# Scale and shift of the normalised rows: from VectorE, beside the first units of a phase, to GpSimd, right behind the transposes

**Trace summary.** One profiled execution on the slowest core, in us unless ns is written; L12 is line 12 of the kernel. 1 busy time (PEld: TensorE's weight loads), 2 busy tenths in 40 slices (PEclk: granted clock), 3 DMA queues, 4 the chain that ended last, 5 costly groups with the idle time before them and its releaser, 6 DMA issues.

```text
span 1016.8 us, 17137 instructions
## 1 busy us (share of the span) xinstructions
PE 993.0 (98%) x6947; PEld 915.3 (90%) x6947; DVE 627.9 (62%) x809; ACT 462.4 (45%) x598; POOL 38.9 (4%) x52
## 2 busy tenths in 40 slices
PE   9999999999999999999999999999999999999997
PEld 8999999988897899999998879899999889899986
DVE  3855455577786785545458477785776664555554
ACT  2543434344565434343434446564654454444442
POOL 2000001000002000000001000000000000000000
PEclk9999999999999999999999999999999999999999
DMA  8566666537642376555542754544565535556541
GB/s 286 184 229 197 199 224 202 200 124 218 173 150 91 117 249 194 177 192 180 189 153 65 214 158 125 156 135 125 167 206 180 193 125 175 198 170 202 169 161 42
DMA packets 142169, 175.26 MB, mean 172 GB/s; under 512 B 7089, under 2 KB 121178, under 8 KB 142118
## 3 DMA queue, kind: packets, MB, share of 16 engines
q1 hardware_dynamic: 138592, 165.50, 51.1%
q0 software_dynamic: 2560, 8.69, 2.6%
q10 hardware_dynamic: 966, 0.35, 0.1%
HBM read 173.43 MB, written 1.09 MB: 172 GB/s over the span
## 4 chain that ended last, share of the span: by engine, by line
PE 85%; DVE 6%; issue 4%; ACT 3%; POOL 1%; DVEq 0%; POOLq 0%; ACTq 0%
PE bank L478 84%; DVE w_lo L919 1%; DVE x_lo L1301 1%; ACT x_hi L949 1%; DVE arena L1290 1%; ACT w_hi L911 1%; PE bank L681 1%; ACT arena L941 1%; POOL rstd L1821 1%; DVE x_rows L1341 1%; DVE stats L1267 0%; POOL rstd L1768 0%; PE bank L581 0%; DVE x_rows L1728 0%; DVE x_rows L1355 0%
## 5 line engine op out<-in xcount | busy, mean ns | idle before, releaser
L919 DVE TENSOR_TENSOR w_lo<-raw,w_hi 128x2048 fp32r<-128x2048 f32 (+1 forms) x156 | 351.5, 2257 | 159.7 <-ACT w_hi L911 159.6
L478 PE MATMUL bank<-x_hi,w_hi 128*128 128x256 f32 x1520 | 432.6, 285 | 5.1 <-DVE x_lo L1301 2.2
L478 PE MATMUL bank<-x_hi,w_lo 128*128 128x256 f32 x1520 | 429.8, 283 | 0.0
L478 PE MATMUL bank<-x_lo,w_hi 128*128 128x256 f32 x1520 | 429.8, 283 | 0.0
L911 ACT ACTIVATE w_hi<-raw 128x2048 fp32r<-128x2048 f32 (+1 forms) x157 | 294.8, 1880 | 104.6 <-PE bank L478 95.0
L478 PEld LDWEIGHTS bank<-x_hi,w_hi 128*128 128x128 f32 x1520 | 290.3, 191 | 13.5 <-issue 8.0
L478 PEld LDWEIGHTS bank<-x_lo,w_hi 128*128 128x128 f32 x1520 | 290.4, 191 | 1.8
L478 PEld LDWEIGHTS bank<-x_hi,w_lo 128*128 128x128 f32 x1520 | 290.4, 191 | 0.2
L478 PE MATMUL bank<-w_hi,arena_r 128*128 128x512 f32 x608 | 174.2, 396 | 0.1
L478 PEld LDWEIGHTS bank<-w_hi,arena_r 128*128 128x128 f32 x608 | 112.1, 189 | 23.8 <-issue 0.5
L478 PE MATMUL bank<-w_lo,arena_r 128*128 128x512 f32 x304 | 96.7, 393 | 0.0
(11 more groups left out here) (150 smaller groups left out, 759.1 us busy)
## 6 DMA issues: line engine op xcount, KB each, us to landing
raw<-w_up SPq DMA_DIRECT2D x76, 512.0 KB, 4.6
raw<-w_down SPq DMA_DIRECT2D x76, 512.0 KB, 4.2
raw<-w_in SPq DMA_DIRECT2D x60, 512.0 KB, 4.5
raw<-w_gate SPq DMA_DIRECT2D x44, 512.0 KB, 4.8
raw<-w_qkv SPq DMA_DIRECT2D x24, 512.0 KB, 4.6
raw<-w_o SPq DMA_DIRECT2D x16, 512.0 KB, 4.2
table<-bias_vectors POOLq DMA_DIRECT2D x12, 256.0 KB, 4.8
raw<-w_pa SPq DMA_DIRECT2D x4, 512.0 KB, 4.4
```

Source lines behind the costliest of these rows:

```text
L478: return nc.tensor.matmul(*a, skip_group_check=True, **k)
L919: last = nc.vector.tensor_tensor(o, i, h.bitcast(F32), ALU.subtract)
```

**Old kernel.**

| | before |
|---|---|
| time, median of 3 | 1018.74 us (1018.58 to 1019.49) |
| profiled execution, its own time | 1018.74 us |
| span of the profile | 1016.8 us |
| TensorE (PE) busy | 993.0 us, 98%, 6947 matmuls |
| TensorE weight loads (PEld) busy | 915.3 us, 90% |
| VectorE (DVE) busy | 627.9 us, 62%, 809 instructions |
| ScalarE (ACT) busy | 462.4 us, 45% |
| GpSimd (POOL) busy | 38.9 us, 4%, 52 instructions |
| chain that ended last, by engine | PE 85%, DVE 6%, issue 4%, ACT 3%, POOL 1% |

**Task.**

```python
def _layernorm(x, g, b):
    mu = jnp.mean(x, axis=-1, keepdims=True)
    var = jnp.mean(jnp.square(x - mu), axis=-1, keepdims=True)
    return (x - mu) * lax.rsqrt(var + LN_EPS) * g + b

def first_block(x, ...):
    for i in range(2):
        h = _multiscale_pool(x, ...) if i == 0 else _diff_attention(x, ...)
        x = _layernorm(ALPHA * x + h, ln_mix_g[i], ln_mix_b[i])
        x = _layernorm(ALPHA * x + _swiglu(x, w_gate[i], w_up[i], w_down[i]), ln_ffn_g[i], ln_ffn_b[i])
    return x
```

**Patch.**

`v_natural` and its calls on VectorE are removed. GpSimd runs `natural` instead, in its program behind the two roots of the same layernorm: it waits for the last transpose and for `gb`, multiplies both row tiles, waits for itself, adds to both, waits for itself, and increments `nat_ready` once. The counts of the waits on `nat_ready` follow. Renaming `BACKWARDS` to `BACK` changes nothing.

```diff
-        def v_natural(eng, link, ev, loaded, i):
-
-            eng.wait_ge(n_turned, 4 * ev + 4)
-            eng.wait_ge(gb_in, loaded)
-            link(V.tensor_tensor(x[:, i, :], x[:, i, :], gb[:, 0, :], ALU.mult))
-            V.tensor_tensor(x[:, i, :], x[:, i, :], gb[:, 1, :], ALU.add).then_inc(nat_ready, 1)
...
         def v_ln_phase(eng, link, ev, phase, unit, nat, g, b, layer):
 
-            eng.wait_ge(nat_ready, 2 * nat)
+            eng.wait_ge(nat_ready, nat)
...
             v_split(eng, u0 + 3)
-            natural(0)
             hidden(0, u0 + 1)
             low(0)
-            natural(1)
             with eng.Fori(1, NCH - 1) as i:
...
-            v_ffn(eng, 0, lambda i: v_natural(eng, link, 0, 48, i))
+            v_ffn(eng, 0)
             v_ln_phase(eng, link, 1, 0, U_V - 1, 1, "ln_ffn_g", "ln_ffn_b", 0)
             for j in range(4):
                 v_split(eng, U_V + j + 2)
-                if j in (1, 2):
-                    v_natural(eng, link, 1, 80, j - 1)
...
-            v_ffn(eng, 1, lambda i: v_natural(eng, link, 3, 112, i))
-
-            eng.wait_ge(nat_ready, 6)
+            v_ffn(eng, 1)
+
+            eng.wait_ge(nat_ready, 3)
...
-            def used(n):
-
-                eng.wait_ge(nat_ready, 2 * n)
-
+            def natural(ev, loaded):
+
+                eng.wait_ge(n_turned, 4 * ev + 4)
+                eng.wait_ge(gb_in, loaded)
+                for i in range(NT):
+                    last = G.tensor_tensor(x[:, i, :], x[:, i, :], gb[:, 0, :], ALU.mult)
+                last.then_inc(nat_link, 1)
+                nat[0] += 1
+                eng.wait_ge(nat_link, 2 * nat[0] - 1)
+                for i in range(NT):
+                    last = G.tensor_tensor(x[:, i, :], x[:, i, :], gb[:, 1, :], ALU.add)
+                last.then_inc(nat_link, 1)
+                eng.wait_ge(nat_link, 2 * nat[0])
+                eng.sem_inc(nat_ready, 1)
+
+            nat = [0]
...
             ln_roots()
-            used(1)
+            natural(0, 48)
             load_gb(("ln_ffn_g", 0), ("ln_ffn_b", 0))
...
             ln_roots()
-            used(2)
+            natural(1, 80)
             load_gb(("ln_mix_g", 1), ("ln_mix_b", 1))
...
             ln_roots()
-            used(3)
+            natural(3, 112)
             load_gb(("ln_ffn_g", 1), ("ln_ffn_b", 1))
```

More of the change, by code:

```diff
@@ L308, in build @@
         nat_ready = sem("nat_ready")
+        nat_link = sem("nat_link")
         v_copied = sem("v_copied")
@@ L1250, in build @@
         TABLE_COLS = (slice(P, SEQ), slice(0, SEQ))
-        BACKWARDS = (slice(P - 1, None, -1), slice(SEQ - 1, None, -1))
+        BACK = (slice(P - 1, None, -1), slice(SEQ - 1, None, -1))
         var_count = [0]
@@ L1369, in v_rms_rows, with v_ffn @@
                                 ALU.mult).then_inc(n_ready, 1)
-        def v_ffn(eng, f, natural):
+        def v_ffn(eng, f):
             u0 = U_FFN[f]
@@ L1455, in v_logits @@
                     src = logit[:, m, c] if a >= A_DSA else bank[2 * (a % 2) + m][:, c]
-                    last = V.tensor_tensor_reduce(logit[:, m, c], src, table[:, slot, BACKWARDS[i]], -SM, 3e38,
+                    last = V.tensor_tensor_reduce(logit[:, m, c], src, table[:, slot, BACK[i]], -SM, 3e38,
                                                   ALU.add, ALU.min, nmax[:, m, i:i + 1])
```

**Effect.** Slower: a run takes 1.4% more time than it did.

| | before | after |
|---|---|---|
| time, median | 1018.84 us (4 runs) | 1033.58 us (1032.63 to 1035.05, 4 runs) |
| ratio, 95% interval | | 1.0145 (1.0133 to 1.0157): slower |
| profiled execution, its own time | 1018.74 us | 1032.62 us |
| span | 1016.8 us | 1030.8 us |
| DVE busy | 627.9 us | 626.7 us |

VectorE (DVE) lost twelve passes worth 14.7 us and is busy for only 1.2 us less: what stayed on it became longer. The groups of the page after show where. Columns: busy, mean ns of one | idle time of the engine before them, and what ended most of it.

The account below looks back on a forecast made before the run. TensorE was taken to bound the kernel, busy for 993.0 of 1016.8 us. Three turns at 2.5 us added 7.5 us, against nothing gained, to 1018.7 us: 1026 us forecast, range 1018.6 to 1032.

Parts of the forecast that it names:

- the freed VectorE time buys nothing: Around the old normalisation passes: taking 12 passes, 14.7 us in all, off VectorE gains nothing, as TensorE hardly waits there.
- two-input SBUF passes of the two engines exclude each other: Behind the three turns: each x_lo or w_lo that finds a GpSimd pass running waits up to 2.3 us.
- a GpSimd pass takes 2.3 us: Each moved pass of 1024 columns, estimated from 4.54 us for 2048 columns; 9.1 us per normalisation.
- each turn costs 2.5 us: Two passes met on the path per turn at half a pass each; 2.5 us for three turns, +7.5 us.
- The case of 4 to 5 us: Cost of one turn if the first w_lo is late as well as the two passes met on the path.
- the sum: Per turn: two passes met at half a pass each, 2.3 us; with first w_lo late, 4 to 5 us.
- The other side: At the meetings VectorE wins and GpSimd alone waits, so time stays 1018.7 us; chance of within 0.2% was 0.16.

**Why the prediction had the direction right and the size wrong.**

The prediction was 1026 us, 7.5 us slower, in a range up to 1032 us. The measured time was 1033.58 us, 14.7 us slower, ratio 1.0145 (1.0133 to 1.0157). A turn, below, is the stretch between two phases in which TensorE transposes the normalised rows and VectorE subtracts to get the low parts of the rows (`x_lo`) and of the first weights (`w_lo`).

Main cause: the moved GpSimd passes and VectorE's subtractions of two SBUF tiles don't run at the same time, the later one waits for the end of the other's instruction, and the new place of the GpSimd passes lays them over the subtractions that TensorE waits for in three turns between phases. The turns cost 3.4, 4.0 and 4.3 us, 11.7 us of the 14.0 by which the span grew, and a fall of TensorE's clock behind the second another 1.6. With the same GpSimd passes started a few units later, where TensorE has work in hand, the kernel took 1019.82 us against 1019.74 for the kernel before.

- **That the freed VectorE time buys nothing: right.** The prediction read it from TensorE being busy for 40.00 and 39.95 of 40 us around the old passes. With the passes left out on both engines the kernel took 1019.97 us against 1019.74.
- **That two-input SBUF passes of the two engines exclude each other: right.** It had been read from one pair of rows, a GpSimd root that took 1.67 us by itself and 3.62 us behind a `w_lo`. The longest `x_lo` pass took 2.87 us, a usual 0.69 us and nearly one GpSimd pass of 2.4 to 2.8 us, while VectorE's passes over a PSUM tile stayed at 1.36 us for four. By the Trainium skill (SBUF — State Buffer, "Summary: rules for kernel authors"), where VectorE has two SBUF inputs and GpSimd reads SBUF, the second one to issue fully blocks until the first finishes. The trace agrees, with these 2.87 us. With each GpSimd pass cut into four the loss fell from 14.7 us to 3.7 us (1023.44 against 1019.74). Two inputs aren't the whole of it: with the GpSimd passes started later, two small VectorE passes over a single SBUF tile together took 2.41 us instead of 0.24, beside one of them.
- **That a GpSimd pass takes 2.3 us: close.** It was scaled from one pass of 4.54 us for twice the columns. The pass took 2.40 us alone and 2.35 to 2.85 us in the turns.
- **That each turn costs 2.5 us: the step that failed.** The prediction counted two meetings at half a pass each, 2.3 us, named 4 to 5 us for the case that the first `w_lo` is late too, and then took a value near the lower one without saying why. Three or four of VectorE's passes met a GpSimd pass in each turn. GpSimd has four passes in a row, and one of them started even between two `x_lo` passes that stand back to back, so the second of the pair waited for almost all of it. In the second turn the additions to VectorE's passes were 2.87 us on the pair of `x_lo` (4.16 instead of 1.29), 0.14 us on the next, 1.11 us on `w_lo` (3.40 instead of 2.29): 4.1 us, and TensorE went on 4.0 us later. In the first turn the four `x_lo` passes took 3.4 us longer in the same way. Three turns make 11.7 us instead of 7.5. The case of 4 to 5 us, for which the prediction had a name, would have been 12 to 15 us and 1031 to 1034 us, so the range up to 1032 didn't cover it.
- **What the sum lacked: TensorE's clock.** Behind the 4.25 us wait of the second turn the granted clock went from 1.00 to 0.91 over the next 96 matmuls, which took 18.54 us instead of 16.94: 1.6 us more. With the second turn's four passes alone on GpSimd the kernel lost 5.4 us: 4.0 us in that turn, and the clock fell behind it again, which would account for the rest. In the first turn the clock fell too (0.79 from 34 to 42 us), but TensorE waited again behind it and lost nothing by it. How long the clock stays down differs between executions, and the changed kernel's whole time goes with its granted clock: 1031.91 us at a mean of 0.995 and 1035.89 us at 0.986. Why it falls wasn't tried apart from the collisions and stays open. The remaining 0.9 us of the span come from a weight transfer that landed later, ahead of the first moved pass; with the GpSimd passes started later the first `x_lo` was as late (31.0 us instead of 29.8) and the median was that of before, so they aren't put down to the change.
- **The other side, that VectorE would win each meeting: wrong here.** It does win some: with the GpSimd passes started later, one that came behind a `w_lo` took up to 4.35 us instead of 2.40. In the three turns GpSimd was started by the last transpose, 1.2 to 1.8 us ahead of the next `x_lo`, and so was first.

**What to carry to other kernels.**

Moving a pass with two SBUF inputs from VectorE to GpSimd isn't parallel work beside VectorE's own passes with two SBUF inputs: the engines take turns, and the same pass holds its turn for 2.40 us on GpSimd where it took 1.22 us on VectorE. Look first whether VectorE's time was wanted at all (is TensorE waiting around the pass?), and if the pass goes to GpSimd nevertheless, start it by an event that lies where the VectorE pass it meets has time in hand, not by the earliest event that its data allows. Where it can't be placed, cutting it into short instructions bounds each wait: four pieces took three quarters of the loss away here, the clock's part among it.

**What the runs showed of the hardware that was not expected.**

- A VectorE instruction of 128x4 with two SBUF inputs took 2.37 us instead of 0.15 beside a GpSimd pass. The wait doesn't depend on how little the instruction reads. Two with a single SBUF tile as input together took 2.41 us instead of 0.24.
- GpSimd's next instruction gets in between two VectorE passes issued back to back: of the pair of `x_lo`, the first took 1.36 us and the second 2.8 (4.16 less 1.36), each against 0.69 alone.
- A wait of about 4.2 us by TensorE amid dense matmuls was followed by a granted clock of 0.91 over the next 19.3 us in one profile and 0.84 over 19.4 us in another. It was at the lower level of 1.2 GHz for the first 4 and 6 us, where a pair of 512-column matmuls took 1.05 us, and then back at 2.4 GHz, where it took 0.62. Waits of 0.9 and 1.5 us at the same place left it at 1.00.
